# Grouped attentions: probabilities divided and then turned, in two parts, over the values of both key heads

## The chip, the cores and the metric

The kernel runs on one core of a Trainium2 chip. The metric is the time of one execution on the device, in microseconds; the median of three runs is given, and one further execution was profiled. The engines are TensorE (PE; PEld is its weight load), VectorE (DVE), ScalarE (ACT), GpSimd (POOL) and the DMA queues, here issued mostly by SyncE (SP).

## The reference

Two blocks follow one another on `x` of 512 tokens by 1024. What the change touches are three attentions in which 8 query heads share 2 key and value heads (4 queries to a key head), 64 wide. The first block has one with a two-sided window (`a`), its second attention (`b`, 8 heads with keys of their own, on a grid) is another kind; the second block has two layers, each with a one-sided window (`c0`, `c1`).

```python
def sliding_window_attention(q, k, v, sink):        # c0, c1; windowed_gqa (a) is alike
    scores = jnp.einsum("bnqkgd,bnskd->bnkgqs", qb, k_band).astype(jnp.float32) * scale
    scores = jnp.where(mask_b, scores + bias, -jnp.inf)
    m = jnp.maximum(jnp.max(scores, axis=-1, keepdims=True), sink_l)
    p = jnp.where(mask_b, jnp.exp(scores - m), 0.0)
    denom = jnp.sum(p, axis=-1, keepdims=True) + jnp.exp(sink_l - m)
    probs = (p / denom).astype(v.dtype)
    out = jnp.einsum("bnkgqs,bnskd->bnqkgd", probs, v_band)
```

Around them stand projections (`w_in`, `w_out`), a short convolution beside each `c` attention, gates beside `a` and `b`, and five wide feed-forward parts. All is float32.

## The kernel before

Activations lie transposed: features on partitions, 512 tokens along the free dimension. A dense product is made of results of 128 features. Each result is eight k steps of three matmuls 128x128 by 128x512 (lines 758 to 760): high part of the weights by high part of the activations, high by low, low by high. The parts are float32r: `hi` is a copy rounded by ScalarE, `lo` the rest, subtracted by VectorE (`rest`, line 1066). A unit of weights (128x1024) is fetched by SP into one of three buffers and split: `w_hi` by ScalarE (line 870), `w_lo` by VectorE (line 1066), or, while an attention runs (`split_g`), by GpSimd (line 1305). Results go round three PSUM banks; VectorE evacuates them (line 1058 and others) and scales by the inverse root.

The attention is woven into dense work. A slot is one k step; `later(n, job)` puts a job n slots on, and jobs of a slot run behind its k step in the order in which they were put down. `Plan` writes one list of jobs, and every engine runs its part of that list in that order. `attend(name, first, period, delay)` puts an attention down in groups: query block `i` (128 queries, 4 blocks) and half `g` (4 heads), so 8 groups, one every 10 slots. With its start called 0, a group has:

- slots 0 to 3, `score`: per head, TensorE multiplies the queries with 128 to 384 keys (line 772) into one of two score banks, and VectorE adds the distance bias into `probs` (line 1228); a score waits for the bias of the last but one;
- after the fourth, `softmax`: VectorE takes the maximum over the group (line 1236), compares it with the sink (1240), negates it (1242);
- slot 5, `exps`: ScalarE, four exponentials in place with their sums (line 995) and one for the sink (999);
- slots 11, 13, 15, `turn`, for each chunk of 128 keys (2 or 3 in `a`, 1 or 2 in `c`): TensorE turns the probabilities of four heads into one of two turn banks (line 786), ScalarE copies them to `probs_t` (line 1008), one of two;
- slots 14, 16, 18, `multiply`: per head a float32 matmul with the turned probabilities as weights and 64 columns of values (line 799). The trace shows it as two passes, so 8 to a job. All heads of a block gather in `value_bank`, queries on partitions.

After both halves of a block `normalise` (VectorE) adds the sink's exponential to the sums (line 1253), inverts them (1255) and divides the output into `out_q` (1261). `turn_out` turns that with four transposes (line 810), ScalarE copies the high part (1013), VectorE takes the rest (`y_lo`, line 1066), and only this frees the turn bank.

Between these jobs, in the same queues, stand in `a` the projections for `b`: evacuation with a turned view (line 1058), `kb_hi`/`qb_hi` on ScalarE (line 935), `kb_lo`/`qb_lo` on VectorE; and in `c` the convolution: evacuations, a product on GpSimd (1363), two additions on VectorE (1205, 1208), a product on GpSimd (1368), then `cv_hi` and `cv_lo`.

Of the kernel before, what the change touches and what calls it, by code (L numbers as in the profile page):

```python
# [108 lines left out]
class Plan:  # L109
# [11 lines left out]
        "stack": ("stacked_hi",), "stack_lo": ("stacked_lo",), "v_evac": (), "v_turn": ("turned", "v_copied"),  # L121
        "project": ("project_hi",), "project_lo": ("project_lo",),
# [5 lines left out]
        "exps": ("exped",), "turn": ("turned", "turn_copied"), "multiply": ("multiplied",),  # L128
        "normalise": ("row_total", "row_inv", "normalised"), "turn_out": ("turned", "y_hi"), "y_lo": ("y_lo",),
# [44 lines left out]
    def run(self, job, key):  # L174
# [6 lines left out]
        if job in ("turn", "turn_out", "v_turn"):  # L181
            self.turns.append((job, key))
        if job == "multiply" and key[2:] == (0, 0):
            self.values.append(("normalised", key[:2]))
        if job == "score":
# [3 lines left out]
        if job == "turn":  # L189
# [157 lines left out]
    def project_v(self, s, t, first):  # L347
# [3 lines left out]
        for n, c in enumerate(starts):  # L351
            self.later(first + 2 * n, "v_turn", s, t, c)
# [174 lines left out]
def value_head(name, h):  # L527
    return h if name == "b" else h // GROUP


def two_blocks(nc, dram, out):
    stack = ExitStack()
    with stack:
# [31 lines left out]
        scaled_sum = sbuf("scaled_sum", [P, TOKENS])  # L565
# [5 lines left out]
        with ExitStack() as on:  # L571
            act_hi = sbuf("act_hi", [P, FF_RING, TOKENS], F32R, on)
            act_lo = sbuf("act_lo", [P, FF_RING, TOKENS], F32R, on)
            rms_first = sbuf("rms_first", [P, TOKENS], F32, on)
        with ExitStack() as on:
# [3 lines left out]
            probs_t1 = sbuf("probs_t1", [P, 2, TOKENS], F32, on)  # L579
            out_q1 = sbuf("out_q1", [P, TOKENS], F32, on)  # L580
            probs_1 = sbuf("probs_1", [P, 3, GROUP, 3 * BLOCK], F32, on)
            with ExitStack() as kv_part:
# [4 lines left out]
                with ExitStack() as part_a:  # L587
                    ka_hi = sbuf("ka_hi", [P, KV_HEADS, TOKENS], F32R, part_a)
                    ka_lo = sbuf("ka_lo", [P, KV_HEADS, TOKENS], F32R, part_a)
                    va = sbuf("va", [P, BLOCKS, KV_HEADS, HEAD], F32, part_a)  # L590
                with ExitStack() as part_b:
                    masked_bias = sbuf("masked_bias", [P, HEADS, 2 * BLOCK], F32, part_b)
                    gates_a = sbuf("gates_a", [P, 2, TOKENS], F32, part_b)
            with ExitStack() as part_m:
# [963 lines left out]
```

## Time and profile before

| | |
|---|---|
| median of 3 runs | 2550.73 us (2550.05 to 2551.12) |
| profiled execution | 2552.07 us, span 2550.3 us |
| PE busy | 2510.3 us (98%) |
| DVE, ACT, POOL busy | 1240.5, 886.2, 276.7 us |
| chain that ended last | PE 90%, DVE 4%, ACT 3% |
| DMA | 235.36 MB, 92 GB/s on average |

The span runs from the first to the last recorded instruction. Busy time of PE counts from the start of a matmul to its modelled end, and neighbours overlap: the time from start to start says what one costs. A row of the order in time has start, length, engine, line, operation, output<-inputs, shapes, and in brackets the idle time before it and what ended that.

### The profile page before, as it was taken

Reading aid. Unit: us, or ns where it says so; the run is one execution under the profiler, and the core shown is the slowest. Engines: PE = TensorE matmul, PEld = TensorE weight load, DVE = VectorE, ACT = ScalarE, POOL = GpSimd, SP = SyncE. Lnnn points to the kernel's source line nnn. Section 1 sums busy time; section 2 is a strip of 40 time slices with the busy share of each in tenths; the row PEclk is TensorE's granted clock in tenths of the full one; section 3 lists DMA queues with packets and bytes.
Section 4 is the critical chain, followed back from the end, with each engine's and each line's share of the span. In section 5 each row is a group of like instructions: output and inputs, shape, how many; then the busy total and the mean of one; then the engine's idle time right before and its main releaser. Section 6 shows DMA issues by size and latency. Waiting matters only on the chain.

```text
span 2550.3 us, 28074 instructions
## 1 busy us (share of the span) xinstructions
PE 2510.3 (98%) x11494; PEld 2072.8 (81%) x11494; DVE 1240.5 (49%) x1524; ACT 886.2 (35%) x1329; POOL 276.7 (11%) x194
## 2 busy tenths in 40 slices
PE   7999999999999999999999999999999999999997
PEld 6887888888888888878888888888888788888886
DVE  5544455434365343465554444543434655544444
ACT  5555434223253222345332222422223444322222
POOL 4242110000030000014200000100000133000002
PEclk9999999999999999999999999999999999999998
DMA  5111333233223333231233332333332322333322
GB/s 163 51 59 50 99 116 98 92 99 99 91 85 105 99 99 93 83 107 59 91 92 99 99 100 85 99 98 99 98 101 83 93 75 75 99 99 95 99 92 70
DMA packets 69423, 235.36 MB, mean 92 GB/s; under 512 B 8752, under 2 KB 11440, under 8 KB 69296
## 3 DMA queue, kind: packets, MB, share of 16 engines
q1 hardware_dynamic: 67632, 230.36, 29.1%
q0 software_dynamic: 1664, 3.22, 0.6%
q8 instruction: 91, 1.49, 0.2%
q14 instruction: 36, 0.29, 0.0%
HBM read 231.35 MB, written 2.19 MB: 92 GB/s over the span
## 4 chain that ended last, share of the span: by engine, by line
PE 90%; DVE 4%; ACT 3%; issue 2%; POOL 0%; DMA 0%; SPq 0%; DVEq 0%; ACTq 0%; POOLq 0%
PE bank L758 28%; PE bank L760 28%; PE bank L759 28%; PE bank L799 2%; PE bank L772 2%; DVE w_lo L1066 2%; PE bank L786 1%; ACT w_hi L870 1%; DVE x L1167 1%; ACT z L861 0%; POOL square_sum L1315 0%; DVE q L1123 0%; DVE z L1058 0%; PE bank L810 0%; PE bank L832 0%
## 5 line engine op out<-in xcount | busy, mean ns | idle before, releaser
L758 PE MATMUL bank<-h_hi,w_hi 128*128 128x512 f32 x2224 | 883.3, 397 | 10.8 <-DVE w_lo L1066 9.4
L760 PE MATMUL bank<-h_hi,w_lo 128*128 128x512 f32 x2224 | 868.6, 391 | 0.0
L759 PE MATMUL bank<-h_lo,w_hi 128*128 128x512 f32 x2224 | 868.2, 390 | 0.0
L1066 DVE TENSOR_TENSOR w_lo<-w_raw,w_hi 128x1024 fp32r<-128x1024 f32 (+1 forms) x387 | 483.8, 1251 | 327.8 <-ACT w_hi L870 327.4
L870 ACT ACTIVATE w_hi<-w_raw 128x1024 fp32r<-128x1024 f32 (+1 forms) x438 | 451.9, 1034 | 413.0 <-PE bank L760 410.4
L758 PEld LDWEIGHTS bank<-h_hi,w_hi 128*128 128x128 f32 x2224 | 419.0, 188 | 97.7 <-DVE w_lo L1066 10.8
L760 PEld LDWEIGHTS bank<-h_hi,w_lo 128*128 128x128 f32 x2224 | 418.6, 188 | 88.7
L759 PEld LDWEIGHTS bank<-h_lo,w_hi 128*128 128x128 f32 x2224 | 419.4, 189 | 81.1 <-issue 2.0
L760 PE MATMUL bank<-act_hi,w_lo 128*128 128x512 f32 x960 | 373.4, 389 | 0.0
L758 PE MATMUL bank<-act_hi,w_hi 128*128 128x512 f32 x960 | 373.4, 389 | 0.0
L759 PE MATMUL bank<-act_lo,w_hi 128*128 128x512 f32 x960 | 373.4, 389 | 0.0
L1058 DVE TENSOR_TENSOR z<-bank,rms_inv 128x512 f32<-128x512 f32 x238 | 168.5, 709 | 295.8 <-PE bank L760 294.9
L1315 POOL TENSOR_TENSOR square_sum<-square_sum,z 128x512 f32<-128x512 f32 x62 | 83.9, 1353 | 1853.0 <-ACT z L861 1852.0
L1167 DVE SCALAR_TENSOR_TENSOR x<-bank,x 128x512 f32<-128x512 f32 x152 | 104.6, 689 | 282.2 <-PE bank L760 282.1
L758 PEld LDWEIGHTS bank<-act_hi,w_hi 128*128 128x128 f32 x960 | 180.2, 188 | 37.5
L759 PEld LDWEIGHTS bank<-act_lo,w_hi 128*128 128x128 f32 x960 | 180.2, 188 | 37.4
L760 PEld LDWEIGHTS bank<-act_hi,w_lo 128*128 128x128 f32 x960 | 180.2, 188 | 37.4
L984 ACT ACTIVATE act_hi<-z 128x512 fp32r<-128x512 f32 x88 | 55.6, 632 | 389.9 <-DVE z L1188 389.9
L979 ACT ACTIVATE z<-z 128x512 f32<-128x512 f32 x88 | 55.6, 632 | 285.0 <-DVE z L1058 285.0
L1305 POOL TENSOR_TENSOR w_lo<-w_raw,w_hi 128x1024 fp32r<-128x1024 f32 x51 | 122.2, 2397 | 274.4 <-ACT w_hi L870 274.4
L1066 DVE TENSOR_TENSOR act_lo<-z,act_hi 128x512 fp32r<-128x512 f32 x120 | 83.1, 693 | 105.0 <-ACT act_hi L984 61.4
L880 ACT ACTIVATE h_hi<-x,gains 128x512 fp32r<-128x512 f32 x56 | 40.4, 722 | 121.8 <-DVE x L1167 121.8
(163 smaller groups left out, 1668.8 us busy)
## 6 DMA issues: line engine op xcount, KB each, us to landing
w_raw<-ffn_wg_dram SPq DMA_DIRECT2D x88, 512.0 KB, 3.5
w_raw<-ffn_wu_dram SPq DMA_DIRECT2D x88, 512.0 KB, 3.5
w_raw<-w_in_dram SPq DMA_DIRECT2D x70, 512.0 KB, 3.5
w_raw<-ffn_wd_dram SPq DMA_DIRECT2D x64, 512.0 KB, 3.5
w_raw<-w_up_dram SPq DMA_DIRECT2D x32, 512.0 KB, 3.5
w_raw<-w_down_dram SPq DMA_DIRECT2D x32, 512.0 KB, 3.8
w_raw<-w_out_dram SPq DMA_DIRECT2D x24, 512.0 KB, 3.5
w_raw<-ffn_wd_dram SPq DMA_DIRECT2D x32, 384.0 KB, 3.1
```

Source lines behind the costliest of these rows:

```text
L758: engine.matmul(to, w_hi[s][:, lhs], hi, start=k == 0, stop=False)
L759: engine.matmul(to, w_hi[s][:, lhs], lo, start=False, stop=False)
L760: product = engine.matmul(to, w_lo[s][:, lhs], hi, start=False, stop=job == "k_last")
L772: product = engine.matmul(score_bank[at % 2][:, 0:count], q[:, block(i)], k[:, start:start + count], start=m == 0, stop=m == len(pairs) - 1)
L870: engine.activation(w_hi[s][:, 0:width], w_raw[s][:, 0:width], ACT.Copy).then_inc(signals["w_hi"].s, 1)
L979: engine.activation(z[zs[1] % Z_RING][:, :], z[zs[0] % Z_RING][:, :], ACT.Silu).then_inc(signals["silued"].s, 1)
L984: engine.activation(act_hi[:, plan.hidden[key] % FF_RING, :], z[zs[1] % Z_RING][:, :], ACT.Copy).then_inc(signals["act_hi"].s, 1)
L1058: engine.tensor_tensor(to, src, scale, ALU.mult).then_inc(signals["evacuated"].s, 1)
L1066: engine.tensor_tensor(lo, value, hi.bitcast(F32), ALU.subtract).then_inc(signals[event].s, 1)
L1167: engine.scalar_tensor_tensor(x[:, m, :], dense_bank[plan.results[r].bank][:, :], factor(r), x[:, m, :], ALU.mult, ALU.add).then_inc(signa ...
L1305: engine.tensor_tensor(w_lo[s][:, 0:width], w_raw[s][:, 0:width], w_hi[s][:, 0:width].bitcast(F32), ALU.subtract).then_inc(signals["w_lo_g ...
L1315: engine.tensor_tensor(to, to, z[zs % Z_RING][:, :], ALU.add).then_inc(signals["scaled_sum" if scaled else "square_sum"].s, 1)
```

## The change

In `a`, `c0` and `c1` (not in `b`) the sums are completed, inverted and multiplied into the probabilities by VectorE (`weigh`) right after `exps`, and the turn waits for this. The turned probabilities are split: ScalarE writes the rounded part, VectorE the rest, both float32r, and only the rest frees the turn bank. The values are split likewise (`v_turn_parts`). A value job is then three matmuls: weights are 128 keys by the 64 values of both key heads, and the turned probabilities of four heads are streamed, 512 columns. The output comes out with features on partitions; of its 128 rows the half that belongs to the group's key head is kept. So nothing is turned: `gather` copies that half (64x512) as high part, and VectorE takes the rest. `value_bank` is so taken by one group at a time, and a group's first value job waits for the `y_lo` of the group before. `normalise` and `turn_out` remain for `b` alone. Buffers are rearranged to make room (`scaled_sum` joins those of the feed-forward, `probs_t` and `out_q` those of `b`).

```diff
         elif job == "multiply" and key[2:] == (1, len(CHUNKS[key[0]][key[1]]) - 1):
             self.add("normalise", key[:2])
+        elif job == "exps" and key[0] != "b":
+            self.add("weigh", key)
+        elif job == "multiply_parts" and key[3] == len(CHUNKS[key[0]][key[1]]) - 1:
+            self.later(1, "gather", *key[:3])
...
     def attend(self, name, first, period, delay):
+        parts = "" if name == "b" else "_parts"
...
-                    self.later(at + delay + 2 * c, "turn", name, i, g, c)
+                    self.later(at + delay + 2 * c, "turn" + parts, name, i, g, c)
                 for c in chunks:
-                    self.later(at + delay + 3 + 2 * c, "multiply", name, i, g, c)
-            self.later(at + delay + 2 * len(chunks) + 5, "turn_out", name, i)
+                    self.later(at + delay + 3 + 2 * c, "multiply" + parts, name, i, g, c)
+            if name == "b":
+                self.later(at + delay + 2 * len(chunks) + 5, "turn_out", name, i)
...
-                    pe.wait_ge(*done("exped", key[:3]))
+                    pe.wait_ge(*done("exped" if job == "turn" else "weighed", key[:3]))
...
+                elif job == "multiply_parts":
...
+                    if c == 0:
+                        pe.wait_ge(*done(*plan.values[value_at["y_lo", key[:3]] - 1]))
+                        pe.wait_ge(*done(*values_need(name)))
+                    pe.wait_ge(*done("turn_lo", key))
+                    engine.matmul(value_bank[:, :], v_hi[:, chunk, :, :].rearrange("p k d -> p (k d)"), turned_hi, start=c == 0, stop=False)
+                    engine.matmul(value_bank[:, :], v_hi[:, chunk, :, :].rearrange("p k d -> p (k d)"), turned_lo, start=False, stop=False)
+                    engine.matmul(value_bank[:, :], v_lo[:, chunk, :, :].rearrange("p k d -> p (k d)"), turned_hi, start=False,
+                                  stop=c == len(CHUNKS[name][i]) - 1).then_inc(signals["multiplied"].s, 1)
...
+                elif job == "turn_parts":
+                    n = chunk_at[key]
+                    act.wait_ge(*done("turned", key))
+                    if n >= 2:
+                        act.wait_ge(*done("multiplied", plan.chunks[BUFFERS[key[0]]][n - 2]))
+                    engine.activation(turned_of[BUFFERS[key[0]]][0][:, n % 2, :], turn_bank[turn_at[job, key] % 2][:, :],
+                                      ACT.Copy).then_inc(signals["turn_copied"].s, 1)
+
+                elif job == "gather":
+                    name, i, g = key
+                    act.wait_ge(*done("multiplied", (*key, len(CHUNKS[name][i]) - 1)))
+                    engine.activation(y_hi_of[name][half(g), :, block(i)], value_bank[half(g), :].rearrange("p (t n) -> p t n", t=4),
+                                      ACT.Copy).then_inc(signals["y_hi"].s, 1)
...
+                elif job == "weigh":
...
+                    v.wait_ge(*done("exped", key))
+                    engine.tensor_tensor(total, total, by_place(sink_exp, name, i, g), ALU.add).then_inc(signals["row_total"].s, 1)
+                    v.wait_ge(*done("row_total", key))
+                    engine.reciprocal(inverse, total).then_inc(signals["row_inv"].s, 1)
+                    v.wait_ge(*done("row_inv", key))
+                    engine.tensor_tensor(probs, probs, inverse.unsqueeze(2).broadcast_to([P, GROUP, count]), ALU.mult).then_inc(signals["weighed"].s, 1)
...
+                elif job == "turn_parts":
+                    turned_hi, turned_lo = (t[:, chunk_at[key] % 2, :] for t in turned_of[BUFFERS[key[0]]])
+                    v.wait_ge(*done("turn_copied", key))
+                    rest(turned_lo, turn_bank[turn_at[job, key] % 2][:, :], turned_hi, "turn_lo")
+
+                elif job == "gather":
+                    name, i, g = key
+                    v.wait_ge(*done("y_hi", key))
+                    rest(y_lo_of[name][half(g), :, block(i)], value_bank[half(g), :].rearrange("p (t n) -> p t n", t=4),
+                         y_hi_of[name][half(g), :, block(i)], "y_lo")
```

## Rows read from the trace of the kernel before

**Rows 1.** Page, part 1: busy us, share of the span, instructions

```profile
PE 2510.3 (98%) x11494; PEld 2072.8 (81%) x11494; DVE 1240.5 (49%) x1524; ACT 886.2 (35%) x1329; POOL 276.7 (11%) x194
```

**Rows 2.** Waits of TensorE: waiting line, releaser: us in total, times, longest

```profile
PE bank L772 <- DVE qa L1123: 4.8, 1, 4.8
...
PE bank L786 <- DVE qa L1066: 1.3, 1, 1.3
```

**Rows 3.** Busy time per engine in the stages of `a` and `c0`

```profile
57.00:164.00 107.00, 105.67 (x612) 91.53 (x613) 58.00 (x98) 50.90 (x128) 28.10 (x12) 0.93 0.19 60
1138.00:1232.00 94.00, 92.94 (x530) 80.05 (x531) 51.66 (x106) 45.42 (x112) 39.92 (x21) 1.00 0.21 68
```

**Rows 4.** Order in time on TensorE, `c0`: start us, us, instruction

```profile
1160.17 1.00 PE L799 MATMUL bank<-v,probs_t 128*128 128x64 f32 x8
1160.98 0.47 PE L758 MATMUL bank<-h_hi,w_hi 128*128 128x512 f32 x1
1161.30 0.39 PE L759 MATMUL bank<-h_lo,w_hi 128*128 128x512 f32 x1
1161.53 0.40 PE L760 MATMUL bank<-h_hi,w_lo 128*128 128x512 f32 x1
...
1163.83 0.60 PE L810 MATMUL bank<-identity,out_q 128*128 128x128 f32 x4
...
1164.50 0.40 PE L759 MATMUL bank<-h_lo,w_hi 128*128 128x512 f32 x1
```

**Rows 5.** Groups by line and shape: count | busy us, mean ns | idle before

```profile
L1066 DVE TENSOR_TENSOR w_lo<-w_raw,w_hi 128x1024 fp32r<-128x1024 f32 x355 | 448.3, 1263 | 293.2 <-ACT w_hi L870 293.2
...
L1236 DVE TENSOR_REDUCE row_max<-probs 128x4 f32<-128x1536 f32 x4 | 7.0, 1753 | 0.1
```

**Rows 6.** Order in time, all engines, groups 2 and 3 of `c0`

```profile
1168.91 0.60 PE L786 MATMUL bank<-identity,probs 128*128 128x128 f32 x4
...
1169.54 0.60 ACT L1008 ACTIVATE probs_t<-bank 128x512 f32<-128x512 f32 x1 [1.71 <-PE bank L786]
...
1169.78 0.42 DVE L1228 SCALAR_TENSOR_TENSOR probs<-dist,bank 128x256 f32<-128x256 f32 x1 [0.94 <-PE bank L772]
...
1171.69 0.17 DVE L1242 TENSOR_SCALAR neg_max<-row_max 128x4 f32<-128x4 f32 x1
...
1173.87 0.19 ACT L999 ACTIVATE sink_exp<-sink_shift 128x4 f32<-128x4 f32 x1
...
1177.13 0.60 PE L786 MATMUL bank<-identity,probs 128*128 128x128 f32 x4
```

**Rows 7.** Order in time in the stage of `a`: first ring, later rows

```profile
66.65 0.19 ACT L999 ACTIVATE sink_exp<-sink_shift 128x4 f32<-128x4 f32 x1
...
68.33 1.05 ACT L870 ACTIVATE w_hi<-w_raw 128x1024 fp32r<-128x1024 f32 x1
...
68.69 0.60 PE L786 MATMUL bank<-identity,probs 128*128 128x128 f32 x4
...
69.46 2.39 POOL L1305 TENSOR_TENSOR w_lo<-w_raw,w_hi 128x1024 fp32r<-128x1024 f32 x1 [8.28 <-ACT w_hi L870]
...
69.91 2.49 DVE L1066 TENSOR_TENSOR kb_lo<-z,kb_hi 128x512 fp32r<-128x512 f32 x1
...
79.37 0.61 PE L786 MATMUL bank<-identity,probs 128*128 128x128 f32 x4
...
85.75 1.07 DVE L1058 TENSOR_TENSOR z<-bank,rms_inv 128x512 f32<-128x512 f32 x1
...
87.96 0.68 DVE L1066 TENSOR_TENSOR kb_lo<-z,kb_hi 128x512 fp32r<-128x512 f32 x1
...
154.23 0.60 PE L786 MATMUL bank<-identity,probs 128*128 128x128 f32 x4
```

**Rows 8.** First turns of `c0`'s group 0 and group 7

```profile
1147.79 0.60 PE L786 MATMUL bank<-identity,probs 128*128 128x128 f32 x4
...
1219.90 0.60 PE L786 MATMUL bank<-identity,probs 128*128 128x128 f32 x4
```

More of the change, by code:

```diff
@@ L121 @@
         "stack": ("stacked_hi",), "stack_lo": ("stacked_lo",), "v_evac": (), "v_turn": ("turned", "v_copied"),
+        "v_turn_parts": ("turned", "v_copied", "v_lo"),
         "project": ("project_hi",), "project_lo": ("project_lo",),
@@ L128 @@
         "exps": ("exped",), "turn": ("turned", "turn_copied"), "multiply": ("multiplied",),
+        "weigh": ("row_total", "row_inv", "weighed"), "turn_parts": ("turned", "turn_copied", "turn_lo"),
+        "multiply_parts": ("multiplied",), "gather": ("y_hi", "y_lo"),
         "normalise": ("row_total", "row_inv", "normalised"), "turn_out": ("turned", "y_hi"), "y_lo": ("y_lo",),
@@ L180, in run @@
             return
-        if job in ("turn", "turn_out", "v_turn"):
+        if job in ("turn", "turn_parts", "turn_out", "v_turn", "v_turn_parts"):
             self.turns.append((job, key))
@@ L184, in run @@
             self.values.append(("normalised", key[:2]))
+        if job == "multiply_parts" and key[3] == 0:
+            self.values.append(("y_lo", key[:3]))
         if job == "score":
@@ L188, in run @@
                 self.groups.setdefault(BUFFERS[key[0]], []).append(key[:3])
-        if job == "turn":
+        if job in ("turn", "turn_parts"):
             self.chunks.setdefault(BUFFERS[key[0]], []).append(key)
@@ L351, in project_v @@
         for n, c in enumerate(starts):
-            self.later(first + 2 * n, "v_turn", s, t, c)
+            self.later(first + 2 * n, "v_turn_parts" if t is None else "v_turn", s, t, c)
     def project(self, s, what, t):
@@ L643, in two_blocks, with last_output @@
         name_of = {0: "a", 3: "c0", 6: "c1"}
+        def last_output(name):
+            return (name, BLOCKS - 1) if name == "b" else (name, BLOCKS - 1, 1)
         def operand(source, k):
@@ L686, in turn_freed @@
                 return done("mean_mixed", key)
-            return done({"v_turn": "v_copied", "turn": "turn_copied", "turn_out": "y_lo"}[job], key)
+            return done({"v_turn": "v_copied", "v_turn_parts": "v_lo", "turn": "turn_copied", "turn_parts": "turn_lo", "turn_out": "y_lo"}[job], key)
         def score_free(n):
@@ L774, in tensor_program @@
                     product.then_inc(signals["scored"].s, 1)
-                elif job == "turn":
+                elif job in ("turn", "turn_parts"):
                     name, i, g, c = key
@@ L914, in scalar_program @@
                     copy.then_inc(signals["stacked_hi"].s, 1)
+                elif job == "v_turn_parts":
+                    act.wait_ge(*done("turned", key))
+                    engine.activation(values[name_of[key[0]]][0].rearrange("p c k d -> p (c k d)"), turn_bank[turn_at[job, key] % 2][:, :],
+                                      ACT.Copy).then_inc(signals["v_copied"].s, 1)
                 elif job == "v_turn":
                     s, t, c0 = key
-                    part = (CHUNKS_V if t is None else CHUNKS_VB)[c0:c0 + 4]
-                    heads = (0, 1) if t is None else (2 * t, 2 * t + 1)
-                    to, at = values[name_of[s] if t is None else "b"], turn_at[job, key]
+                    part = CHUNKS_VB[c0:c0 + 4]
+                    heads = (2 * t, 2 * t + 1)
+                    to, at = vb, turn_at[job, key]
                     act.wait_ge(*done("turned", key))
@@ L1005, in scalar_program @@
                     act.wait_ge(*done("turned", key))
-                    if n >= 2:
+                    if i == 0 and g == 0:
+                        act.wait_ge(*done("multiplied", ("a", BLOCKS - 1, 1, len(CHUNKS["a"][BLOCKS - 1]) - 1)))
+                    else:
                         act.wait_ge(*done("multiplied", plan.chunks[BUFFERS[name]][n - 2]))
-                    engine.activation(turned_of[BUFFERS[name]][0:rows, n % 2, :], turn_bank[at % 2][0:rows, :], ACT.Copy).then_inc(signals["turn_copied"].s, 1)
+                    engine.activation(probs_t[0:rows, n % 2, :], turn_bank[at % 2][0:rows, :], ACT.Copy).then_inc(signals["turn_copied"].s, 1)
                 elif job == "turn_out":
```

77 lines of the change are left out of this document (41 added, 36 removed).

## The prediction, made before the changed kernel ran

> **What bounds the kernel now.** I read the page first, then the waits of TensorE, then the three stages that hold a grouped attention, and last the order in time. The page shows TensorE busy for 98% of the span [rows 1]; nothing else comes near. The list of TensorE's waits is short: 1.3 us for a turn that needs its bank, 4.8 us before the first score, little else [rows 2]. So time is won by taking work from TensorE and lost when TensorE waits. The three stages look alike there: TensorE full, VectorE about half busy, 58.0 of 107 us in `a` and 51.7 of 94 us in `c0` (`c1` has the same plan) [rows 3]. Every program runs its jobs in the written order, so a VectorE job that waits holds all VectorE jobs behind it.
>
> **What TensorE loses.** An old value job is eight short passes. In time it runs from 1160.17 to 1160.98, and the dense matmul behind it takes 0.32 us instead of 0.23: 0.81 + 0.09 = 0.90 us [rows 4]. The new job is three matmuls of 512 columns with rounded operands, the shape of a dense step, 3 x 0.23 = 0.69 us. It can't be cheaper than the dense rows, and at 0.32 each it would be 0.96 us; I take 0.69, since its neighbours are of its own kind. Saved: 0.21 us a job. By their windows the two `c` attentions have 28 such jobs and `a` has 20: 48 x 0.21 = 10.1 us. The turned output goes in three attentions, 12 times four transposes: 1163.83 to the second matmul behind it is 0.67 us, less one 0.23, so 0.44 us each, 5.3 us [rows 4]. The 1.3 us wait was for a bank that such an output still held [rows 2], and goes too. Together 16.7 us. The turns of probabilities and of values stay.
>
> **What the others get.** VectorE gets, per group (half a query block, four heads), `weigh`: two tiny operations and one multiplication of 4 x 256 or 4 x 384 elements. 128x1024 between SBUF tiles is 1.26 us on average and 1536 are read in 1.75 us by the maximum [rows 5]; 512 cost 0.68 [rows 7]. I take 1.22 and 1.76 us plus 0.45 us for the small ones, 1.7 and 2.2 us. Below that the price can't go unless one input is read faster than in any row; above it stands GpSimd's 2.39 us for 1024 [rows 7]. Each chunk adds a subtraction of 512 (0.6 us back to back), and each group one for its output instead of one per block. ScalarE gets 12 more copies of 0.6 us, which fit beside its half-idle time unless they queue. Over `a` this is 8 weighs (about 15 us), 20 subtractions (12 us): VectorE rises to some 85 of 100 us. No DMA is added or moved; the weight fetches wait for splits that have two units of slack.
>
> **What lies on the path.** The order in `c0` shows a ring [rows 6]: second turn of a group 1168.91, its copy 1169.54 to 1170.14, fourth biased score of the next group 1169.78, the negated maximum 1171.69, the last exponential 1173.87 to 1174.06, first turn 1177.13. Before, 3.07 us were idle between exponentials and turn. Now the fourth bias stands behind the rest of the second turned chunk, which is there no earlier than 1170.17 + 0.6: one us later. And `weigh` comes between exponential and turn, 1.7 us in `c`, 2.2 in a three-chunk `a` group, with 0.13 us to TensorE. From first turn to first turn the bare ring is then 2.5 + 0.65 + 0.6 + 0.6 + 6.1 = 10.4 us in `c` (TensorE alone needs 10.1) and 12.3 us in `a` (11.9 to 12.2). That costs 0.2 to 0.4 us a group; what decides is the queue.
>
> Behind the waiting `weigh` stand, on VectorE: the evacuation of a projection (1.0 us in `a`, where it is read turned [rows 7], 0.6 in `c`), its lower part (`kb_lo`, `qb_lo`, `cv_lo`), the convolution's two additions (1.5 us), the group before's output, the next group's biases. For the evacuation waits ScalarE's copy (`kb_hi`), and behind that its copy of the next turn; for the biases waits TensorE, which has two score banks. I walked each ring in job order with these durations. Two as examples. `a`, group 0 to 1 [rows 7]: exponentials end 66.84, `weigh` 68.55, the evacuation only then, 69.6, so `kb_hi` 70.2, a copy of values, the weight split (1.05) 71.5, the copy of the first turn 72.1, its rest 72.7, the second bias 73.1. The fourth score, due at 71.4, waits for that bias; `kb_lo`, rests and softmax follow, and the turn that stood at 79.37 starts at 81.6: 12.9 us for 10.3 of TensorE. `c0`, group 3 to 4: the convolution's additions stand behind `weigh`, the fourth score waits 2.2 us for its bank, and the softmax ends 3.7 us too late.
>
> Against TensorE alone, from the first turn of group 0 to that of group 7: `a` 85.5 us in the trace [rows 7], less 1.3, 18 value jobs (3.8) and 3 outputs (1.3), 79.1; my rings are 12.9, 14.6, 15.2, 13.3, 12.9, 14.7, 13.1 = 96.7, so 17.6 us of waits. The longest are those in which a projection's evacuation and its lower part both stand behind `weigh` (groups 1, 2, 5). `c`: 72.1 us [rows 8] less 2.5 and 1.3, 68.3; waits of 0.3 before group 0, then 0.7, 0.4, 3.7, 0.5, 0.5, 1.6, 7.7 us, twice 15.4. Outside: the rest of `v` stands in the VectorE chain that the 4.8 us wait ends on [rows 2], +0.6; at the end of each `c` the last convolution part is due when it was, so its output's 0.44 us is not won, +0.9. Sum of waits 17.6 + 15.4 + 0.6 + 0.9 = 34.5 us against 16.7: 17.8 us slower.
>
> About 14 us of these waits come from one thing. A weight split on GpSimd ran 69.46 to 71.85, and `kb_lo`, issued at 69.91, ended at 72.40, 2.49 us instead of 0.68 [rows 7]: VectorE operations with both inputs in SBUF wait for GpSimd's. The split on ScalarE follows the exponentials, so GpSimd will want to start in the middle of the `weigh` multiplication and run for 2.4 us from its end, where `kb_lo`, `qb_lo` or the additions come. I count 2.4, 2.4, 0.8, 0.7 us in `a` and 3.8 in each `c`. Whether they meet hangs on orders within 1 us, so I take half: 34.5 - 7 = 27.5 us of waits, net +10.8.
>
> The Trainium skill, "SBUF — State Buffer", section "Who interferes with whom", says that a Vector instruction with two SBUF inputs and a GpSimd instruction that reads SBUF lock each other out for the whole instruction, whichever issues first. The `kb_lo` row agrees. By that rule all collisions count, +17.8 us; without it +3.8 us.
>
> The profiled run took 2552.07 us, 1.8 around a span of 2550.3; with the change 2562.9. The median is 1.3 lower, and so is my forecast: 2561.5 us.
>
> **Rivals.** First, the other side: the ring stays bare. VectorE does the evacuations and lower parts in its wait for the exponentials (2.2 us in the trace [rows 6]), 21 rings lose 0.3 us each, with the 1.5 outside 7.8 us: 8.9 us faster, 2541.8. For it: VectorE has 15% left and nothing waited before. Against it: the job order puts most of these jobs after `weigh`, not before. It decides at waits under 11.6 us. 18%.
>
> Second, a draw: waits near 16.7 us, half of my walk, within 0.2% (5.1 us, about what a measurement of this kernel can tell from no change), 2551. For it: a late TensorE gives the others time, so a wait can save the next. 20%.
>
> Third, worse: every collision with GpSimd counts, and `weigh` itself, two SBUF operations, is caught by a running split or convolution product once in each attention (up to 2.4 us): +18 to +25 us, 2568 to 2576. For it: GpSimd is busy 28 of 107 and 40 of 94 us [rows 3]. The chance is 22%; the forecast itself has 40%.
>
> That the change doesn't do what it says would mean that the fp32r values run at the fp32 pace: 0.21 us lost a job, another 10 us. I give it nothing of its own.
>
> **How the numbers follow.** Slower by over 0.2%: 62%. Within: 20%. Faster: 18%. The range leaves the ends of the first and third case out: 2543 to 2576; that of the likeliest alone is 2555 to 2568.
>
> **What would show it.** Right: value jobs at 0.69 us; TensorE's waits listed at the first turn of a group on `weigh` and at scores on the biases, 20 to 35 us in all; GpSimd's splits starting as `weigh` ends; `kb_lo` or the convolution's additions above 2 us. Wrong: turns that wait under 0.4 us a group; VectorE idle before `weigh` but nothing late after it; or waits on the rest of a turned chunk before a value job, which I find in time everywhere.

## The result, and the profile after

The changed kernel takes 2575.26 us (median of 4 runs, 2574.69 to 2576.19) against 2550.39 (2549.86 to 2551.12) for the kernel before in the same session: 1.0096 times, 95% interval 1.0084 to 1.0108, so 24.9 us slower. The forecast was 2561.5 us, 10.8 slower. The direction and the places of the waits came out, the size did not.

Three views of the changed kernel follow: part 1 of its page (before: [rows 1]), the list of TensorE's waits (columns as in [rows 2]) and the stages of `a` and `c0` (as in [rows 3], each made longer by about what the stage grew). The last has the stretch, its length, busy time and count of PE, PEld, DVE, ACT and POOL, the granted clock of TensorE, the DMA share and GB/s. The line numbers are those of the changed kernel: scores are line 785, turns 799, value jobs 825 to 827, biases 1274, the division 1299 to 1303, VectorE's lower parts 1112; a unit of weights is split in lines 896 (ScalarE) and 1370 (GpSimd).

```profile
PE 2507.3 (97%) x11206; PEld 2053.2 (80%) x11206; DVE 1301.9 (51%) x1623; ACT 893.2 (35%) x1341; POOL 281.2 (11%) x194
```

```profile
PE bank L785 <- DVE probs L1274: 15.2, 16, 2.7
...
PE bank L799 <- DVE probs L1303: 7.8, 5, 2.6
PE bank L785 <- DVE q L1169: 5.5, 2, 2.8
PE bank L785 <- DVE qa L1169: 5.5, 1, 5.5
...
PE bank L799 <- DVE turned_a_lo L1112: 1.0, 1, 1.0
...
PE bank L825 <- DVE turned_a_lo L1112: 0.4, 1, 0.4
```

```profile
57.00:178.00 121.00, 104.69 (x489) 83.82 (x490) 85.69 (x136) 53.80 (x132) 31.75 (x12) 0.93 0.16 50
1154.00:1251.00 97.00, 91.58 (x441) 73.67 (x442) 68.80 (x134) 46.92 (x115) 39.56 (x20) 0.98 0.22 66
```

TensorE is 3.0 us less busy and the span 23.7 us longer. Two waits are new: 15.2 us of scores that wait for a bias (line 1274) and 7.8 us of turns that wait for the division (line 1303). VectorE's busy time in `a` went from 58 of 107 to 86 of 121 us, as forecast (85). So VectorE isn't full; TensorE waits all the same.

By stage, first score to first score of what follows (`a`) or to the first product with `cv_hi` (`c0`, `c1`): `a` 111.1 us before, 125.4 after, +14.4; `c0` 90.1, 94.2, +4.1; `c1` 91.7, 94.1, +2.3. With 1.1 before the first score and 1.8 in the stretches between and behind, that is the 23.7 us.

One place shows the mechanism, the start of the third ring of `a` (a ring runs from the first turn of a group to that of the next), all engines in order of time:

```profile
94.08 0.19 ACT L1029 ACTIVATE sink_exp<-sink_shift 128x4 f32<-128x4 f32 x1
94.17 1.04 ACT L896 ACTIVATE w_hi<-w_raw 128x1024 fp32r<-128x1024 f32 x1
94.30 0.16 DVE L1299 TENSOR_TENSOR row_sum<-row_sum,sink_exp 128x4 f32<-128x4 f32 x1 [3.35 <-ACT sink_exp L1029]
...
94.71 1.76 DVE L1303 TENSOR_TENSOR probs<-probs,row_inv 128x1536 f32<-128x1536 f32 x1
...
95.29 3.41 POOL L1370 TENSOR_TENSOR w_lo<-w_raw,w_hi 128x1024 fp32r<-128x1024 f32 x1 [11.15 <-ACT w_hi L896]
96.39 2.86 DVE L1112 TENSOR_TENSOR kb_lo<-z,kb_hi 128x512 fp32r<-128x512 f32 x1
96.53 0.84 PE L799 MATMUL bank<-identity,probs 128*128 128x128 f32 x4 [2.62 <-DVE probs L1303]
```

VectorE stands 3.35 us at the division and waits for the exponentials. ScalarE's weight split follows them at once, so GpSimd issues its part at 95.29, in the middle of the multiplication. It runs 3.41 us in place of 2.40, the first microsecond spent waiting for the multiplication, and `kb_lo`, issued at 96.39, ends 0.55 us after GpSimd: 2.86 us instead of 0.68 [rows 7]. The turn has waited 2.62 us for the division, and the biases behind `kb_lo` are later still.

### The profile page after: what moved, and what is told of

Same layout as the page of the kernel before. It is cut to its first block and busy times, and to the rows that moved or that the text cites. A ratio compares the mean times of both kernels' runs of the same rounds, so it can differ in the third digit from the quotient of the medians.

```text
span 2574.0 us, 27567 instructions
## 1 busy us (share of the span) xinstructions
PE 2507.3 (97%) x11206; PEld 2053.2 (80%) x11206; DVE 1301.9 (51%) x1623; ACT 893.2 (35%) x1341; POOL 281.2 (11%) x194
## 5 line engine op out<-in xcount | busy, mean ns | idle before, releaser
L771 PEld LDWEIGHTS bank<-act_hi,w_hi 128*128 128x128 f32 x960 | 180.2, 188 | 37.3
L772 PEld LDWEIGHTS bank<-act_lo,w_hi 128*128 128x128 f32 x960 | 180.2, 188 | 37.3
L1025 ACT ACTIVATE probs<-probs,neg_max 128x256 f32<-128x256 f32 (+3 forms) x128 | 62.7, 491 | 66.9 <-DVE neg_max L1288 66.8
```

The source lines that it names most:

```text
L771: engine.matmul(to, w_hi[s][:, lhs], hi, start=k == 0, stop=False)
L772: engine.matmul(to, w_hi[s][:, lhs], lo, start=False, stop=False)
L1025: exps = engine.activation(probs[:, n, 0:count], probs[:, n, 0:count], ACT.Exp, bias=stats(neg_max, i, g)[:, n:n + 1], scale=EXP_SCALE[nam ...
```

## Experiments: three causes, left out one by one

Three things can be left out of the changed kernel: the division (D), the lower parts of the turned chunks (L), and GpSimd's company (G, its subtraction cut from 1024 columns to 64). All eight kernels were timed, and, as a control, the kernel before with G out. Medians in us; before stood at 2550.4 to 2551.2 in all sessions.

| left out | median | interval of the ratio to before | against the changed kernel |
|---|---|---|---|
| nothing | 2575.3 | 1.0084 to 1.0108 | |
| G | 2560.1 | 1.0021 to 1.0046 | -15.2 |
| L | 2561.7 | 1.0030 to 1.0060 | -13.6 |
| D | 2551.6 | 0.9994 to 1.0013 | -23.7 |
| L, G | 2546.0 | 0.9969 to 0.9988 | -29.3 |
| D, G | 2543.9 | 0.9960 to 0.9982 | -31.4 |
| D, L | 2542.6 | 0.9956 to 0.9979 | -32.7 |
| D, L, G | 2539.1 | 0.9937 to 0.9970 | -36.2 |
| before, G | 2550.9 | 0.9990 to 1.0008 | |

**Without the division.**

```diff
-            self.add("weigh", key)
+            pass
...
-                    pe.wait_ge(*done("exped" if job == "turn" else "weighed", key[:3]))
+                    pe.wait_ge(*done("exped", key[:3]))
...
```

> The changed kernel without the division (sums, reciprocals and the multiplication of the probabilities are left out, so the output is that of undivided probabilities); the turn waits for the exponentials alone. Theory A (the division stands in VectorE's in-order queue, waits there for the exponentials and holds the biases and lower parts behind it): the stretch from first to last score falls to that of before less what TensorE saves, so the whole comes to 2550.4 - 16.7 = about 2534, at most 2540. Rival B (the lower parts of the turned chunks, the gathers and the value matmuls that wait for them are what is late): most of the loss stays, 2560 to 2575. In between, the loss is shared in that proportion.

Measured 2551.6, between the two. Nearly all that the change lost goes, but TensorE's saving doesn't appear. The scores still wait 6.0 us for biases.

**GpSimd's subtraction cut**, in the changed kernel and in before.

```diff
-                    engine.tensor_tensor(w_lo[s][:, 0:width], w_raw[s][:, 0:width], w_hi[s][:, 0:width].bitcast(F32),
+                    engine.tensor_tensor(w_lo[s][:, 0:64], w_raw[s][:, 0:64], w_hi[s][:, 0:64].bitcast(F32),
```

> The changed kernel with GpSimd's subtraction cut from 1024 columns to 64 (the rest of those lower parts of the weights is not computed), so that GpSimd hardly meets VectorE any more. Theory A' (meetings of GpSimd's subtraction with the two-input multiplication and lower parts are worth the whole 14 us that the walk found): about 14 us less than the changed kernel, 2558 to 2563, once what the same cut gives to the kernel before (its own run) is taken off. Rival (VectorE finds its time elsewhere, as halving the 14 us in the forecast supposed): at most 7 us less, 2568 or more. If what is late is only the wait for the exponentials: no change, 2573 to 2577.

> The kernel before with the same cut of GpSimd's subtraction to 64 columns (the rest of those lower parts is not computed): the control of the run with the changed kernel. In before the waits of TensorE on VectorE in the grouped attentions are 6.1 us in all, some of them with GpSimd at work, so 2546 to 2551 by every theory. What it falls is taken off the fall of the changed kernel.

Measured 2560.1 and 2550.9: 15.2 us and nothing. In the kernel before VectorE meets GpSimd too (`kb_lo`, 2.49 us [rows 7]), and the cut shows that nothing is lost by it. The waits of TensorE on biases and on the division in the changed kernel with the cut:

```profile
PE bank L785 <- DVE probs L1274: 8.7, 14, 2.7
...
PE bank L799 <- DVE probs L1303: 3.9, 2, 2.7
```

From 23.0 to 12.6 us in sum. By stage `a` takes 119.2 us (-6.2), `c0` 91.0 (-3.2), `c1` 89.4 (-4.6, of which some 1.5 are TensorE's clock, see below): 14.1 us, 12.5 without the clock's part, where the forecast's walk had counted 14 and then halved it.

**Without the lower parts, and in pairs.**

```diff
-                    rest(turned_lo, turn_bank[turn_at[job, key] % 2][:, :], turned_hi, "turn_lo")
+                    pass
...
-                    engine.matmul(value_bank[:, :], v_hi[:, chunk, :, :].rearrange("p k d -> p (k d)"), turned_lo, start=False, stop=False)
+                    engine.matmul(value_bank[:, :], v_hi[:, chunk, :, :].rearrange("p k d -> p (k d)"), turned_hi, start=False, stop=False)
...
```

The second value matmul takes the high part again, so TensorE does as much as in the changed kernel; the value job and the turn bank now wait for ScalarE's copy alone.

> The changed kernel without the division and without the lower parts of the turned chunks (VectorE's subtraction is left out; the second value matmul takes the high part again, so TensorE does as much). If the 16 us that are missing from the run without the division (2551.6 in place of 2535) are waits behind these lower parts: 2534 to 2541. If TensorE's saving isn't there (its new jobs cost more than they look): 2548 to 2552.

> The changed kernel without the division and with GpSimd's subtraction cut to 64 columns. The cut gives 15.2 us with the division there and 0 in the kernel before. If the meetings cost time only where VectorE is short of it, which it is not without the division: 0 to 4 us under the run without the division, 2548 to 2552. If they cost TensorE's time by themselves: 10 us or more, under 2542.

> The changed kernel with the division, without the lower parts of the turned chunks (left out as in the run that leaves both out). If lower parts and division are two separate costs: about 16 us under the changed kernel, 2557 to 2562. If VectorE's lack of time is one thing to which both add (each is worth more while the other is there): 20 to 30 us, 2545 to 2555. If the division alone is late: within 6 us of 2575.

Measured 2542.6, 2543.9 and 2561.7. The first fell short of its band, so even these two leave something; the second gave 7.7 us where at most 4 were expected: GpSimd costs without the division too. The third lies in the "two separate costs" case, but the first shows that division and lower parts are not separate: apart they are worth 23.7 and 13.6 us, 37.3 in sum, and without both only 32.7 go.

> The changed kernel without division, without the lower parts of the turned chunks (left out, the second value matmul takes the high part) and with GpSimd's subtraction cut to 64 columns. If these three are all that the change lays on the path, TensorE's saving is left: 2550.8 - 16.7 = 2534, up to 2538 with a start that varies by a microsecond or two. If another wait is left (the rest of the values, the gathered outputs, ScalarE's copies): 2540 or more, as the run without division and lower parts, 2542.6.

> The changed kernel with the division, without the lower parts of the turned chunks (left out), and with GpSimd's subtraction cut to 64 columns. Apart they give 13.5 and 15.2 us. If they are separate: 28 to 29 us together, 2546 to 2548. If each takes from the same shortage of VectorE: 18 to 25 us, 2550 to 2557.

Measured 2539.1 (just between the two cases) and 2546.0 (as for separate costs). With all three out, the list of TensorE's waits holds this on the biases, and nothing on a turned chunk:

```profile
PE bank L785 <- DVE probs L1274: 1.0, 1, 1.0
```

So TensorE's saving was real: 12.0 us are left of it at the end, and by stage `a`, `c0` and `c1` take 103.4, 86.6 and 88.0 us, 14.8 less than before.

Read as a cube (each cause in or out), no cause has one price. The division costs 23.7 us with both others there, 19.1 without the lower parts (2561.7 - 2542.6), 16.2 without GpSimd, 6.9 alone. The lower parts cost 13.6, and 4.8 alone; GpSimd's company 15.2, and 3.5 alone. Alone they sum to 15.2 us, together to 36.2. Beside the division the other two do add: 13.6 and 15.2 apart, 29.3 without both. With the division each overlaps: division and lower parts are worth 32.7 together, not 37.3; division and GpSimd's company 31.4, not 38.9.

## Experiments: moving the work instead

If VectorE merely stood in the wrong place, a better order would win. Each of these kernels computes all that the changed one does.

**Division by columns**, four operations with a column as scalar.

```diff
-                    engine.tensor_tensor(probs, probs, inverse.unsqueeze(2).broadcast_to([P, GROUP, count]), ALU.mult).then_inc(signals["weighed"].s, 1)
+                    for n in range(GROUP):
+                        at = place(name, 4 * g + n)
+                        weighed = engine.tensor_scalar(probs[:, n], probs[:, n], row_inv[:, i % 2, at:at + 1], None, ALU.mult)
+                    weighed.then_inc(signals["weighed"].s, 1)
```

> The changed kernel with the multiplication written as four operations of one tile by a column of reciprocals (a column as the scalar) in place of one operation of two tiles; same place in the queue. If meeting GpSimd is a matter of two tiles read at a time, as the traces suggest and the Trainium skill (SBUF — State Buffer, Who interferes with whom) has it, the multiplication meets no longer and GpSimd's w_lo stays at 2.4 us: 3 to 8 us less, 2567 to 2572 (the lower parts of projections still meet). If any VectorE operation meets it, or if only the wait for the exponentials counts: 2573 to 2578, by what four operations take more than one.

Measured 2590.1, ratio 1.0152 (1.0137 to 1.0167): slower than either case. Four operations that GpSimd doesn't meet, then the four that it meets, their third by itself, and GpSimd:

```profile
111.74 1.41 DVE L1305 TENSOR_SCALAR probs<-probs,row_inv 128x384 f32<-128x384 f32 x4
...
96.05 3.49 DVE L1305 TENSOR_SCALAR probs<-probs,row_inv 128x384 f32<-128x384 f32 x4
...
96.72 2.50 DVE L1305 TENSOR_SCALAR probs<-probs,row_inv 128x384 f32<-128x384 f32 x1
...
96.63 2.37 POOL L1373 TENSOR_TENSOR w_lo<-w_raw,w_hi 128x1024 fp32r<-128x1024 f32 x1 [13.53 <-ACT w_hi L896]
```

Undisturbed, the four take 1.41 us, less than the one of 1.76. But where GpSimd starts, at 96.63, it gets in behind the second and runs undisturbed to 99.00; the third ends only at 99.21. One-tile operations meet GpSimd as well, and cutting one operation in four lets GpSimd in between. The turns wait 22.4 us for the division instead of 7.8. The section of the Trainium skill that the expectation leaned on ("SBUF — State Buffer", "Who interferes with whom") names two tiles read at a time as one cause of a meeting, but lists this form too among those that can take both port pairs; the expectation left that out, and the trace agrees with the Trainium skill.

**On ScalarE**, the multiplication as four activations with the reciprocal as scale.

```diff
+                    act.wait_ge(*done("row_inv", key))
+                    for n in range(GROUP):
+                        at = place(name, 4 * g + n)
+                        weighed = engine.activation(probs[:, n, 0:count], probs[:, n, 0:count], ACT.Copy, scale=row_inv[:, i % 2, at:at + 1])
+                    weighed.then_inc(signals["weighed"].s, 1)
...
```

> The changed kernel with the multiplication on ScalarE (four activations with the reciprocal as scale) in place of VectorE; sums and reciprocals stay where they are. If VectorE's time, with its meetings with GpSimd, is what the division costs (the run with GpSimd's cut says 15 us of it): 10 to 18 us less, 2557 to 2565, unless ScalarE's copies of turned chunks come later in turn. If the chain of exponentials, sums, multiplication and turn is too long by itself: within 5 us of the changed kernel, 2570 to 2580.

Measured 2593.9, ratio 1.0168 (1.0153 to 1.0183), slower than either case. In order of time:

```profile
96.24 2.13 ACT L1047 ACTIVATE probs<-probs,row_inv 128x384 f32<-128x384 f32 x4 [0.44 <-DVE row_inv L1311]
98.28 1.04 ACT L896 ACTIVATE w_hi<-w_raw 128x1024 fp32r<-128x1024 f32 x1
98.42 1.11 PE L799 MATMUL bank<-identity,probs 128*128 128x128 f32 x4 [3.03 <-ACT probs L1047]
...
99.34 0.59 ACT L1053 ACTIVATE qa<-bank 64x512 fp32r<-64x512 f32 x1
...
99.97 0.69 DVE L1122 TENSOR_TENSOR qa<-bank,qa 64x512 fp32r<-64x512 f32 x1 [3.18 <-ACT qa L1053]
```

VectorE is spared the multiplication and stands 3.18 us at its next job, the lower part of the gathered output, because ScalarE's copy of it now stands behind exponentials, division and weight split. Over the three attentions the turns wait 16.4 us for the division and the scores 21.1 us for biases.

**Division four slots later.**

```diff
-            self.add("weigh", key)
+            self.later(4, "weigh", *key)
```

> The changed kernel with the division put four slots later in the written order, two slots ahead of the turn that needs it. If the loss comes from the place in the in-order queue (VectorE waits at the division for the exponentials, and the biases behind it wait along): the waits of the scores on the biases (15.2 us in all) go for the most part and those of the turns on the division (7.8) grow by less: 2558 to 2567. If it comes from the multiplication's own time and its meetings with GpSimd, wherever it stands: 2571 to 2580, waits moved from the scores to the turns.

Measured 2627.2, ratio 1.0299 (1.0282 to 1.0317), worse than either case. In order of time:

```profile
97.25 2.34 POOL L1370 TENSOR_TENSOR w_lo<-w_raw,w_hi 128x1024 fp32r<-128x1024 f32 x1 [15.70 <-ACT w_hi L896]
97.82 0.69 DVE L1112 TENSOR_TENSOR qa<-bank,qa 64x512 fp32r<-64x512 f32 x1 [3.52 <-ACT qa L1043]
98.54 1.06 DVE L1299 TENSOR_TENSOR row_sum<-row_sum,sink_exp 128x4 f32<-128x4 f32 x1
...
99.86 1.76 DVE L1303 TENSOR_TENSOR probs<-probs,row_inv 128x1536 f32<-128x1536 f32 x1
...
101.67 1.11 PE L799 MATMUL bank<-identity,probs 128*128 128x128 f32 x4 [5.81 <-DVE probs L1303]
```

VectorE still stands 3.5 us, now at the gathered output that comes first, and then an addition of 128x4 is locked out by GpSimd, 1.06 us for 0.16. The turns wait 56.9 us for the division over the three attentions.

**Turns three slots later, then two, with and without the later division.**

```diff
-        self.attend("a", 7, 10, 11)
+        self.attend("a", 7, 10, 14)
...
-        self.attend(name, 5, 10, 11)
+        self.attend(name, 5, 10, 14)
```

> The changed kernel with the turns, and all behind them, three slots later than the scores (14 in place of 11) in the grouped attentions. If the ring of VectorE, ScalarE and TensorE from scores to turns sets the pace (the forecast's walk), three slots of about 0.9 us of TensorE's work come between: the waits of the turns (7.8) go and the biases gain with them, 2555 to 2566. If the biases wait for VectorE's place in its queue alone, only the turns' waits go: 2566 to 2570. If the meetings with GpSimd take VectorE's time itself and VectorE is full: 2571 or more.

Measured 2592.4, ratio 1.0163 (1.0146 to 1.0180). By the number this is the third case (2571 or more), but the cause is one that no case names. In order of time:

```profile
92.24 0.20 ACT L1029 ACTIVATE sink_exp<-sink_shift 128x4 f32<-128x4 f32 x1
92.34 1.05 ACT L896 ACTIVATE w_hi<-w_raw 128x1024 fp32r<-128x1024 f32 x1
...
93.28 0.58 ACT L1037 ACTIVATE turned_a_hi<-bank 128x512 fp32r<-128x512 f32 x1
...
94.56 0.68 DVE L1112 TENSOR_TENSOR turned_a_lo<-bank,turned_a_hi 128x512 fp32r<-128x512 f32 x1
...
95.30 0.50 PE L825 MATMUL bank<-turned_a_hi,va_hi 128*128 128x512 f32 x1 [3.67 <-DVE turned_a_lo L1112]
```

The turns wait no more for the division. But the second chunk, turned at 88.2, is copied at 93.3 behind the exponentials, its lower part stands behind the multiplication, and the value jobs wait, 30.4 us over the three attentions. The other three in this row (13, 13 and 12 for 14; the division four, five and four slots later; and 13 with the division in place):

> The changed kernel with the division four slots later and the turns, with all behind them, two slots later (13 in place of 11): the two moves that lost time alone, together. In the changed kernel VectorE stands 15.3 us in the first attention and 12.2 us in the second at the division, waiting for the last exponential; moved four slots on that wait went (3.5 us and 1.6 us), but the turn two slots behind it then waited 12.8 and 21.7 us. If VectorE's standing in its queue is the cause, both waits go: 2540 to 2560. If VectorE only finds another place to stand (the lower part of a turned chunk, the gathered output): 2568 or more.

> As the run before, the division one slot later still (five slots), behind the first bias of the next group. By the standing in the queue: within 6 us of the run with four; the side depends on whether the exponentials end before the fourth slot. By VectorE's own time: the same as with four, 2568 or more.

> Division four slots later, turns one slot later (12). By the standing in the queue the turn has about 1.1 us less than with 13 after a division of 2.1 us: 5 to 20 us slower than with 13, and over 40 us faster than with 11 (2627).

> Turns two slots later (13) and the division right behind the exponentials as in the changed kernel. VectorE still stands at the division for about 15 and 12 us, so by the standing in the queue most of the loss stays: 2565 to 2592 (three slots gave 2592, where ScalarE's copies of turned chunks fell behind the exponentials). If it is only the distance from exponentials to turns that counts: as fast as the run with both moves, under 2560.

Measured 2583.4, 2590.6, 2596.1 and 2580.5. The second is 7.2 us from the first, where at most 6 were expected of the standing in the queue. The third is 12.7 us slower than with 13, as expected, but only 31.1 faster than with 11, where over 40 were expected. Of the last the second case (under 2560) is out. Of the first, the case that VectorE only finds another place to stand holds. From the list of VectorE's waits in `a`:

```profile
DVE turned_a_lo L1112 <- ACT turned_a_hi L1037: 19.0, 12, 2.8
...
DVE row_sum L1299 <- ACT sink_exp L1029: 2.7, 3, 1.4
```

In the changed kernel the same two lines read:

```profile
DVE row_sum L1299 <- ACT sink_exp L1029: 15.3, 8, 3.4
DVE turned_a_lo L1112 <- ACT turned_a_hi L1037: 12.5, 11, 2.0
```

**The lower part one slot behind the turn.**

```diff
+        if job == "turn_parts":
+            self.later(1, "turn_rest", *key)
...
```

> The changed kernel with VectorE's lower part of a turned chunk one slot behind the turn in the written order, where the chunk's copy is done (three slots before the value job in all, two now). If VectorE's stand there (12.5 us in the first attention, 6.1 in the second) is a cause: 5 to 15 us less, 2560 to 2570. If it is only a place to stand, and the wait moves on to the division or to the value job, as in the runs that moved the division: 2572 to 2590.

Measured 2591.2, ratio 1.0159 (1.0144 to 1.0174), 1 us above the second case. VectorE stands 2.0 us there in `a` in place of 12.5, and 17.4 at the division; the value jobs wait 22.1 us in all three. Only a place to stand.

So the order isn't at fault in one spot: seven moves of it, and two other forms of the multiplication, all lost 5 to 52 us against the changed kernel. No kernel that does all the work beat the one before.

**TensorE's clock.** In the changed kernel the clock falls to the lower of its two levels (1.2 in place of 2.4 GHz) behind four waits of 2.6 to 2.8 us. Ten idle matmuls were put into each of the four.

```diff
+            def keep_busy(turn_key):
+                at = turn_at["turn_parts", turn_key]
+                pe.wait_ge(*turn_freed(at - 2))
+                for _ in range(10):
+                    engine.matmul(turn_bank[at % 2][:, :], h_hi[:, 1, 0:P], h_hi[:, 0, :], start=True, stop=True)
...
```

> The changed kernel with ten idle matmuls (of 0.23 us each, into a bank that the next turn overwrites) ahead of four waits of 2.6 to 2.8 us: a turn at 96.5 and a score at 143.6 in the first attention, the first scores of the two others. They fill waits that stand there anyway. If TensorE's low clock after such waits (6.8, 3.4, 3.4 and 3.4 us at 0.5 in the records) is part of the loss: the records at 0.5 behind these four places go, and 4 to 9 us with them, 2566 to 2571. If VectorE sets the pace there and TensorE's low clock lies under it: records go, time within 2 us of 2575. If the low clock has nothing to do with the waits: both stay.

Measured 2573.4, ratio 1.0087 (1.0072 to 1.0102): 1.9 us less, no more than a measurement can tell. The windows of TensorE (length, busy, granted clock, DMA share, GB/s), first the changed kernel's third ring of `a` and the start of `c0`, then the latter with idle matmuls:

```profile
96.60:103.20 6.60, 5.27 (x17) 0.52 0.25 82
...
1154.80:1158.00 3.20, 3.20 (x10) 0.53 0.06 8
```

```profile
1154.80:1158.00 3.20, 2.96 (x17) 1.00 0.00 0
```

In `c0` and `c1` the clock stays up and the stages are 1.5 and 1.4 us shorter (92.7 both). In `a` the falls came later, behind other waits, and the stage takes 125.4 us as it did: the third ring, now 3.4 us at the lower level in place of 6.8, lasts 16.43 us after 16.41. There VectorE sets the pace and the low clock lies under it.

Such a wait is not always followed by a fall. With GpSimd's subtraction cut, the first score of `c1` waits as long, and the clock stays up (the score, then the stretch behind it, columns as in [rows 3]):

```profile
2047.78 0.30 PE L785 MATMUL bank<-k_hi,q 128*128 128x128 f32 x1 [2.79 <-DVE q L1169]
...
2047.78:2051.20 3.42, 3.42 (x19) 2.99 (x20) 1.70 (x5) 1.24 (x2) 0.15 (x2) 1.00 0.56 161
```

What decides it, the runs don't show.

## Why the prediction was right in kind and wrong in size

**TensorE's saving, 16.7 us: right within some 2 us.** Value jobs take 0.69 us from start to start in the trace after, as forecast; one in `c0`, with the dense matmul behind it:

```profile
1187.74 0.39 PE L825 MATMUL bank<-turned_c_hi,v_hi 128*128 128x512 f32 x1
1187.97 0.39 PE L826 MATMUL bank<-turned_c_lo,v_hi 128*128 128x512 f32 x1
1188.20 0.40 PE L827 MATMUL bank<-turned_c_hi,v_lo 128*128 128x512 f32 x1
1188.43 0.39 PE L771 MATMUL bank<-h_hi,w_hi 128*128 128x512 f32 x1
```

With all three causes out, the first turn of group 0 and that of group 7 lie 80.0 us apart in `a` and 67.9 in `c0` and `c1`, where the forecast's TensorE alone has 79.1 and 68.3. Of the saving 14.8 us appear in the stages (7.7, 3.5 and 3.7, where the steps give 7.3, 4.7 and 4.7) and 12.0 in the median.

**Where TensorE waits: right.** Turns on the division and scores on biases are the two new waits. Their sum, 15.2 + 7.8 = 23.0, lies in the forecast's 20 to 35. The sign that would have shown it wrong, waits on a turned chunk's rest before a value job, is 0.4 us, once; another 1.0 us is a turn's.

**The rings of `c`: right, with every meeting counted.** From the first turn of group 0 to that of group 7 the walk has 68.3 + 7.4 = 75.7 us, and 75.3 were measured; the longest waits are those of the fourth ring in both. By stage +3.0 and 0.45 for the end were walked, +4.1 measured in `c0` and +2.3 in `c1`. These two differ by the clock: before had a low clock at the start of `c1`, not of `c0`, the changed kernel at both. With the idle matmuls, which keep it up, both take 2.6 us more than `c0` before.

**The meetings with GpSimd: the failed step.** "Whether they meet hangs on orders within 1 us, so I take half". The forecast so had 7 us for them; the cut took 14.1 by stages (12.5 without the clock's part) and 15.2 by medians, all or nearly all of the walk's 14. Halving made sense only if a meeting were chance. It is not: four of the weight splits in `a` stand right behind the exponentials in ScalarE's queue and start 0.1 us after the last of these has started, GpSimd's part 1.12 us later, and VectorE starts the division when the same exponential ends. One event releases both, and all four met. One is shown above; GpSimd's other three in the changed kernel, each longer than its 2.40:

```profile
81.26 2.88 POOL L1370 TENSOR_TENSOR w_lo<-w_raw,w_hi 128x1024 fp32r<-128x1024 f32 x1 [6.70 <-ACT w_hi L896]
...
125.17 3.41 POOL L1370 TENSOR_TENSOR w_lo<-w_raw,w_hi 128x1024 fp32r<-128x1024 f32 x1 [5.53 <-ACT w_hi L896]
...
154.47 2.87 POOL L1370 TENSOR_TENSOR w_lo<-w_raw,w_hi 128x1024 fp32r<-128x1024 f32 x1 [9.99 <-ACT w_hi L896]
```

It isn't so in every place: in `c0` three splits stand behind the exponentials, and two met the division (2.90 and 2.89 us). The third did not, since in GpSimd's queue a product of the convolution stood before it:

```profile
1226.96 1.05 ACT L896 ACTIVATE w_hi<-w_raw 128x1024 fp32r<-128x1024 f32 x1
...
1229.40 1.29 POOL L1433 TENSOR_TENSOR z<-z,conv_y 128x512 f32<-128x512 f32 x1 [6.19 <-DVE z L1104]
1230.64 2.38 POOL L1370 TENSOR_TENSOR w_lo<-w_raw,w_hi 128x1024 fp32r<-128x1024 f32 x1
```

This step is about 7 of the 14.1 us that were missed. By the rule of the Trainium skill that the forecast cites ("SBUF — State Buffer", "Who interferes with whom") all meetings count, and the 15.2 us of the cut agree with that.

**The rings of `a`: walked 4 us short.** The stage grew by 14.4 where the steps give 17.6 - 7.3 = 10.3. From first turn to first turn the rings last 12.45, 14.56, 16.41, 13.46, 13.02, 15.84, 14.79 us, 100.5 for 96.7; the third, sixth and seventh are long. In sum it isn't the meetings: the walk gave them 6.3 us in `a`, and the cut took 6.2 from the stage; with the cut the rings still last 94.1 us, where the walk less its 6.3 has 90.4. The sixth is as long with GpSimd cut (15.77) and 12.47 without the division, so that part is VectorE's queue itself, not GpSimd. The seventh is 11.77 with GpSimd cut, 3.0 us less: beside the meeting at 154.47 it holds one that the walk doesn't name, the softmax's comparison with the sinks behind the split of 163.49:

```profile
164.81 1.11 DVE L1286 TENSOR_TENSOR row_max<-row_max,sinks 128x4 f32<-128x4 f32 x1
```

The low clock behind the waits, which the walk did not have, cost nothing that shows there. Which term of the walk was too short stays open.

The remaining 3 us are the start of `a` (+1.1 for +0.6), 1.8 us in stretches where nothing was forecast, and the step from span to median. The waits before the first scores of `c0` and `c1` fall into these stretches and grew by 1.1 us, from the line below, of the kernel before, to the 5.5 us of the list above:

```profile
PE bank L772 <- DVE q L1123: 4.4, 2, 2.2
```

The start of `a` lies anywhere from 57.4 to 59.8 us in the profiles of the changed kernel and its variants, so what of it belongs to the change stays open.

**The rivals.** The third (+18 to +25, 22%) has the time, but only half of its reasons. Every meeting counted, yes; but the multiplication itself was never caught: all 24 of them took 0.69, 1.23 or 1.76 us by their size, and it was GpSimd that waited. The time it allowed for this came from the rings of `a` instead, so that its sum fits is luck. The first, the bare ring, asked that VectorE do other work in its wait for the exponentials; it stands there 15.3 us in `a`, idle, as the written order said.

## What to carry to other kernels

In a loop that runs through several in-order queues, a busy share of 70% need not be room: here VectorE, 71% busy in `a`, stood 15.3 us there for exponentials while TensorE waited. Costs in such a loop need not add: each of the three here was worth about three to four times more with the others present, so leave causes out in all combinations before you price one. And two engines released by the same event, in operations that lock each other out, met here wherever nothing else stood between (four of four in `a`, two of three in `c0`); don't discount that as chance.

## What the runs showed of the hardware

- GpSimd and a VectorE operation on two SBUF tiles lock each other out in either order: GpSimd's split took 3.41 us in place of 2.40 behind a multiplication, `kb_lo` 2.86 in place of 0.68 behind GpSimd. A small one is no exception: an addition of 128x4 took 1.06 us in place of 0.16.
- A multiplication by a column of scalars is faster than one of two tiles (four of 384 in 1.41 us, one of 1536 in 1.76), but waits for GpSimd all the same: the third of four took 2.50 us and ended 0.21 us after GpSimd's operation of 2.37.
- After waits of 2.62 and 2.78 us TensorE ran at the lower clock level, dense matmuls 0.43 us apart in place of 0.23, for 6.8 and 3.4 us; after one of 2.79 us, in another kernel, it did not. Ten matmuls without use in the wait kept it at the higher level.
